# One hybrid decoder layer on 8 cores: own rows fetched once and turned on chip, gains spread by TensorE, last transfer in halves, fewer stores, shorter Newton steps

## The edit

- `own_rows` now has the core's rows once, in 128 partitions: token t's columns by halves in partitions t and 64 + t. It is fetched first, into `x_again`, which stays to the end. TensorE turns it by eight transposes into PSUM and VectorE multiplies the gains in from there; `x_t` and `x_rows` are gone. The sum of squares is taken from the same tile, and a small matmul adds the two halves of each token.
- The constants, `twice` with them, are one transfer at the start.
- The post-norm gains come as one row of 8 KB; TensorE spreads it with a row of ones, after the first half of the output projection, and ScalarE copies it out of PSUM.
- The last transfer of the stream is issued as two of 512 KB, each with its own semaphore.
- The output is stored by two transfers instead of four, and the host puts it in order.
- The last root has Newton steps of two instructions instead of three.
- Tiles start at the allocator's base, and the program is built with a smaller DMA scratch.

```diff
         self.eng, self.sem, self.n = eng, sem, 0
 
+    def also(self, ins):
+        self.n += 1
...
-        x_rows2, _ = place("x_rows2", [P, D], at=at_sq)
         sqs, _ = place("sqs", [P, 2, UNIT], at=at_sq)
-        x_t, _ = place("x_t", [P, KT, T], at=at_ptm)
...
+                if v == len(UNITS) // 2 - 1:
+
+                    sp.dma_start(raw[:, slot, 0, :], stream[v, :, 0, :]).then_inc(raw_in[slot], 16)
+                    sp.dma_start(raw[:, slot, 1, :], stream[v, :, 1, :]).then_inc(last_in, 16)
+                    return
                 sp.dma_start(raw[:, slot, :, :], stream[v]).then_inc(raw_in[slot], 16)
 
-            sp.dma_start(x_t[:, :, :], own_t).then_inc(small_in, 16)
+            sp.dma_start(x_again[:, :, :], own_rows).then_inc(small_in, 16)
             sp.dma_start(nw[:, :], norms).then_inc(small_in, 16)
-            sp.dma_start(cst[:, :], consts[:, P:]).then_inc(small_in, 16)
+            sp.dma_start(cst[:, :], consts).then_inc(small_in, 16)
             for v in range(PAIRS):
                 pair(v)
-            sp.dma_start(x_rows2[:, :], own_rows).then_inc(own_in, 16)
-            sp.dma_start(twice[:, :], consts[:, 0:P]).then_inc(ik_in, 16)
             sp.dma_start(ik_raw[:, :, :], ikw).then_inc(ik_in, 16)
             for v in range(PAIRS, len(UNITS) // 2):
                 pair(v)
                 if ("out", 0, 0) in UNITS[2 * v:2 * v + 2]:
 
                     sp.wait_ge(u_full, 48)
-                    for par in range(2):
-                        half = slice(T * par, T * par + T)
-                        cols = own_rows[half, :].rearrange("t (g s n) -> s t g n", g=2, s=2)[par]
-                        sp.dma_start(x_again[half, :, :], cols).then_inc(again_in, 16)
-                        gains = post_w.rearrange("a (g s n) -> s a g n", g=2, s=2)[par]
-                        sp.dma_start(post_b[half, :, :], gains.broadcast_to([T, 2, GC])).then_inc(again_in, 16)
+                    sp.dma_start(post_row[:, :], post_w).then_inc(post_in, 16)
             for g in range(2):
                 sp.wait_ge(final, g + 1)
-                for par in range(2):
-                    at = WIDTH * g + GC * par
-                    sp.dma_start(out[:, at:at + GC], o_rows[T * par:T * par + T, g, :]).then_inc(stored, 16)
-            sp.wait_ge(stored, 64)
+                sp.dma_start(out[:, g, :], o_rows[:, g, :]).then_inc(stored, 16)
+            sp.wait_ge(stored, 32)
...
             def own_squares():
-                act.wait_ge(own_in, 16)
-                nc.scalar.activation(junk[:, :], x_rows2[:, :], ACT.Square,
+                act.wait_ge(small_in, 48)
+                nc.scalar.activation(junk[:, :, :], x_again[:, :, :], ACT.Square,
                                      accum_out=r_own[:, 1:2]).then_inc(own_sq, 1)
 
+            def gains_spread():
+                for g in range(2):
+                    act.wait_ge(post_full, g + 1)
+                    nc.scalar.activation(post_b[:, g, :], ps[:, KEYS + g, :], ACT.Copy).then_inc(post_ready, 1)
+
+            own_squares()
...
                 if kind == "unit":
                     split(it[1])
-                    if it[1] == 7:
-                        own_squares()
+                    if UNITS[it[1]] == ("out", 0, 15):
+                        gains_spread()
...
+                if u == len(UNITS) - 1:
+                    pe.wait_ge(last_in, 16)
+                    return
...
+            def turn_own():
+
+                pe.wait_ge(small_in, 48)
+                for g in range(2):
+                    for i in range(4):
+                        ins = nc.tensor.transpose(ps[:, SCORES + g, P * i:P * i + P], x_again[:, g, P * i:P * i + P],
+                                                  ident)
+                ins.then_inc(own_turned, 1)
+                pe.wait_ge(own_sq, 1)
+                mm(ps[:, SCORES + 2, 0:1], twice, r_own[:, 1:2], start=True, stop=True).then_inc(own_sum, 1)
+
+            def spread_gains():
+
+                pe.wait_ge(post_in, 16)
+                pe.wait_ge(const_ready, 1)
+                pe.wait_ge(u_ready, 48)
+                for g in range(2):
+                    for par in range(2):
+                        at = WIDTH * g + GC * par
+                        ins = mm(ps[T * par:T * par + T, KEYS + g, :], one_row[0:1, :], post_row[:, at:at + GC],
+                                 start=True, stop=True)
+                    ins.then_inc(post_full, 1)
+
+            turn_own()
...
+                        if what == ("out", 0, 15):
+                            spread_gains()
...
             def own_rows_weighed():
 
                 st.then(V.memset(mark[:, :], 0.0))
-                dve.wait_ge(small_in, 48)
-                V.tensor_tensor(own[:, :, :], x_t[:, :, :], nw[:, 0:KT].unsqueeze(2).to_broadcast([P, KT, T]),
-                                ALU.mult).then_inc(own_ready, 1)
+                dve.wait_ge(own_turned, 1)
+                for g in range(2):
+                    tiles = slice(8 * g, 8 * g + 8)
+                    gains = nw[:, tiles].rearrange("p (s i) -> p i s", s=2)
+                    ins = V.tensor_tensor(own[:, tiles, :].rearrange("p (s i) t -> p i s t", s=2),
+                                          ps[:, SCORES + g, :].rearrange("p (i s t) -> p i s t", i=4, s=2),
+                                          gains.unsqueeze(3).to_broadcast([P, 4, 2, T]), ALU.mult)
+                ins.then_inc(own_ready, 1)
 
             def own_factors():
-                dve.wait_ge(own_sq, 1)
-                st.then(V.tensor_scalar(r_own[:, 1:2], r_own[:, 1:2], 1.0 / D, EPS, ALU.mult, ALU.add))
+                dve.wait_ge(own_sum, 1)
+                st.then(V.tensor_scalar(r_own[:, 1:2], ps[:, SCORES + 2, 0:1], 1.0 / D, EPS, ALU.mult, ALU.add))
                 finish(rsqrt(r_own[:, 1:2], r_own[:, 0:1], r_own[:, 2:3]))
...
             def weigh_rows(g):
 
                 dve.wait_ge(row_sq, g + 1)
-                dve.wait_ge(again_in, 64)
+                dve.wait_ge(post_ready, g + 1)
                 V.tensor_tensor(o_w[:, g, :], ps[:, (ROWS_P + g) % 2, :], post_b[:, g, :],
                                 ALU.mult).then_inc(weighed, 1)
+
+            def row_factors():
+
+                a, y, u, z = [ssq[:, n:n + 1] for n in range(4, 8)]
+                total = ps[:, MISC, 0:1]
+                st.also(V.tensor_scalar(z, total, -0.5 / D, -0.5 * EPS, ALU.mult, ALU.add))
+                st.then(V.tensor_scalar(a, total, 1.0 / D, EPS, ALU.mult, ALU.add))
+                st.then(V.tensor_scalar(u.bitcast(I32), a.bitcast(I32), 1, None, ALU.logical_shift_right))
+                st.then(V.tensor_scalar(y.bitcast(I32), u.bitcast(I32), -1.0, RSQRT_SEED, ALU.mult, ALU.add))
+                for _ in range(3):
+                    st.then(V.tensor_scalar(u, y, y, z, ALU.mult, ALU.mult))
+                    st.then(V.tensor_scalar(y, u, 1.5, y, ALU.add, ALU.mult))
...
-                    st.then(V.tensor_scalar(ssq[:, 4:5], ps[:, MISC, 0:1], 1.0 / D, EPS, ALU.mult, ALU.add))
-
-            finish(rsqrt(ssq[:, 4:5], ssq[:, 5:6], ssq[:, 6:7]))
...
-            "own_t": np.ascontiguousarray(rows.T.reshape(KT, P, T).transpose(1, 0, 2)),
-            "own_rows": np.concatenate([rows, rows]),
+            "own_rows": np.ascontiguousarray(rows.reshape(T, 2, 2, GC).transpose(2, 0, 1, 3).reshape(P, 2, GC)),
...
-    nc = bacc.Bacc("TRN2", target_bir_lowering=False, num_devices=1)
+    nc = bacc.Bacc("TRN2", target_bir_lowering=False, num_devices=1, dynamic_dma_scratch_size=1024)
```

More of the change, by code:

```diff
@@ L350, in __init__ @@
         self.eng, self.sem, self.n = eng, sem, 0
+    def also(self, ins):
+        self.n += 1
+        ins.then_inc(self.sem, 1)
     def then(self, ins):
@@ L355, in then, with build @@
         self.eng.wait_ge(self.sem, self.n)
-def build(nc, stream, own_t, own_rows, consts, norms, ikw, post_w, out):
+def build(nc, stream, own_rows, consts, norms, ikw, post_w, out):
     with ExitStack() as ctx:
-        used_bytes = [16640]
+        used_bytes = [(nc.sbuf_base + 255) // 256 * 256]
         def place(name, shape, dt=F32, at=None):
@@ L408, in build @@
         spared, _ = place("spared", [P, SEQ], F32R, at=at_score)
-        cst, _ = place("cst", [P, P + 4])
+        cst, _ = place("cst", [P, 2 * P + 4])
         ones, _ = place("ones", [P, P])
-        twice, _ = place("twice", [P, P])
+        one_row, _ = place("one_row", [P, T])
+        x_again, _ = place("x_again", [P, 2, GC])
         of_tokens, _ = place("of_tokens", [P, BLOCKS, P], F32R, at=at_idx + 10240)
@@ L423, in build @@
         mark, _ = place("mark", [P, 2])
-        pos, pos_t, logg, nslope, ident = cst[:, 0:1], cst[:, 1:2], cst[:, 2:3], cst[:, 3:4], cst[:, 4:]
+        twice, ident = cst[:, 0:P], cst[:, P + 4:]
+        pos, pos_t, logg, nslope = [cst[:, P + n:P + n + 1] for n in range(4)]
         dist, _ = place("dist", [P, SPAN], at=at_ptr)
```

(39 more changed lines are left out.)

## The computation

```python
def hybrid_layer(x, mem, ...):
    h = rms_norm(x, pre_norm_w)
    z = h @ w_in                                  # one projection, split among all branches
    y_ret = silu(rg) * head_group_norm(retention(rq, rk, rv))
    y_dsa = silu(ag) * dsa_attention(aq, ak, av, iq, ik, iw, top_k=128)
    y_mem = silu(mg) * memory_cross_attention(mq, mem)
    merged = (sigmoid(g_ret) * (y_ret @ w_up_ret) + sigmoid(g_dsa) * (y_dsa @ w_up_dsa)
              + sigmoid(g_mem) * (y_mem @ w_up_mem))
    out = merged @ w_o                            # 2048 x 2048
    return x + rms_norm(out, post_norm_w)
```

## Baseline

| | before |
|---|---|
| time, median of 3 | 681.93 us (681.61 to 683.44) |
| span of the profiled execution, slowest core (5) | 672.8 us |
| spans of the 8 cores | 663.8 to 672.8 us |
| TensorE matmul busy | 590.9 us (88%) |
| VectorE, ScalarE, GpSimd busy | 165.5, 155.4, 61.3 us |
| first matmul starts | 10.27 us |
| one instruction of the last Newton steps, and from one's start to the next | 0.17 us, 0.19 us |
| read from HBM by one core | 217.34 MB, 324 GB/s over the span |

### Its profile

How to read it: one execution, slowest core, us unless ns; L and a number is a source line. 1 busy time by engine, 2 the same in 40 slices (tenths; PEclk the granted TensorE clock), 3 DMA queues, 4 the chain that set the end, 5 groups by cost and what they waited for, 6 DMA issues and landing times.

```text
span 672.8 us, 9685 instructions; the slowest of 8 cores (663.8 to 672.8 us)
## 1 busy us (share of the span) xinstructions
PE 590.9 (88%) x4054; PEld 346.4 (51%) x4054; DVE 165.5 (25%) x306; ACT 155.4 (23%) x246; POOL 61.3 (9%) x46
## 2 busy tenths in 40 slices
PE   3567997999999988999999999999998999875764
PEld 1115864465655556666566655677665557511211
DVE  0142324113432695225100015001322220110102
ACT  0215530112232332233211111124333222100000
POOL 1026620000000000001000000004201000000000
PEclk9787998999999998999999999999999999996998
DMA  8999999999999999999999999999999999999991
GB/s 262 339 339 343 321 307 334 312 332 341 336 340 345 324 343 339 340 335 337 334 340 339 339 335 327 339 332 315 334 334 340 346 341 326 329 339 297 340 342 54
DMA packets 31179, 218.50 MB, mean 325 GB/s; under 512 B 3616, under 2 KB 3872, under 8 KB 4896
## 3 DMA queue, kind: packets, MB, share of 16 engines
q1 hardware_dynamic: 31136, 217.88, 96.8%
HBM read 217.34 MB, written 0.52 MB: 324 GB/s over the span
## 4 chain that ended last, share of the span: by engine, by line
PE 63%; DMA 29%; DVE 5%; SPq 1%; issue 1%; ACT 0%; POOL 0%; DVEq 0%; ACTq 0%
DMA raw<-stream 29%; PE ps L816 25%; PE ps L942 7%; PE ps L921 4%; PE ps L834 4%; PE ps L922 3%; PE ps L923 3%; PE ps L877 3%; PE ps L878 3%; PE ps L879 3%; PE ps L849 3%; DVE score L1352 2%; DVE top L1350 1%; PE ps L951 1%; PE ps L1001 1%
## 5 line engine op out<-in xcount | busy, mean ns | idle before, releaser
L816 PE MATMUL ps<-raw,own 128*64 128x512 f32 x832 | 205.3, 619 | 28.1 <-DMA raw<-stream 28.1
L816 PEld LDWEIGHTS ps<-raw,own 128*64 128x64 f32 x832 | 54.3, 140 | 118.3 <-issue 83.2
L573 POOL TENSOR_TENSOR xl<-raw,xh 128x224 fp32r<-128x224 f32 x24 | 31.5, 1311 | 460.7 <-ACT xh L633 460.7
L834 PEld LDWEIGHTS ps<-raw,q 128*64 128x64 f32 x768 | 44.8, 139 | 37.1 <-issue 19.3
L708 ACT ACTIVATE ut<-ps,nw 128x512 f32<-128x512 f32 (+1 forms) x48 | 29.6, 618 | 136.4 <-PE ps L923 136.4
L1206 DVE SCALAR_TENSOR_TENSOR tr<-ps,nw,tr 128x512 fp32r<-128x512 f32 (+1 forms) x48 | 31.8, 662 | 116.5 <-ACT tr L690 116.0
L680 ACT ACTIVATE kz<-ps 128x512 f32<-128x512 f32 (+1 forms) x48 | 25.3, 526 | 150.1 <-PE ps L834 150.1
L834 PE MATMUL ps<-raw,q 128*64 128x128 f32 x768 | 51.6, 277 | 7.5 <-DMA raw<-stream 7.5
L877 PE MATMUL ps<-xh,tr 128*128 128x256 f32 (+3 forms) x160 | 55.3, 346 | 0.0
L921 PE MATMUL ps<-pt_hi,xh 128*128 128x256 f32 (+3 forms) x160 | 53.3, 333 | 0.6 <-DVE mark L1286 0.6
L942 PE MATMUL ps<-raw,ut 128*64 128x128 f32 x768 | 52.3, 279 | 0.0
(11 more groups left out here) (172 smaller groups left out, 501.6 us busy)
## 6 DMA issues: line engine op xcount, KB each, us to landing
raw<-stream SPq DMA_DIRECT2D x204, 1024.0 KB, 14.1
x_rows<-own_rows SPq DMA_DIRECT2D x1, 1024.0 KB, 23.2
ik_raw<-ikw SPq DMA_DIRECT2D x1, 640.0 KB, 25.2
x_t<-own_t SPq DMA_DIRECT2D x1, 512.0 KB, 3.8
x_again<-own_rows SPq DMA_DIRECT2D x2, 256.0 KB, 15.4
post_b<-post_w SPq DMA_DIRECT2D x2, 256.0 KB, 18.5
out<-o_rows SPq DMA_DIRECT2D x4, 128.0 KB, 2.3
cst<-consts SPq DMA_DIRECT2D x1, 66.0 KB, 4.0
```

The costliest lines, as they stand in the source:

```text
L573: nc.gpsimd.tensor_tensor(lo[:, CUT:], src[:, CUT:], hi[:, CUT:].bitcast(F32), ALU.subtract).then_inc(lo_pool, 1)
L816: ins = mm(ps[T * par:T * par + T, p % 2, :], rows[:, k, :], w[:, GC * par:GC * par + GC], start=k == 0, stop=k == units_of(name) - 1)
L834: ins = mm(ps[rows, KEYS, at:at + P], q_of[m][:, n, :], w[:, P * n:P * n + P], start=n == 0 or n == (2 if m == M else 1), stop=n == 7 or m ...
```

## On the chip

Run time went down by 1.6%.

| | before | after |
|---|---|---|
| time, median of 5 | 681.93 us (681.04 to 683.47) | 669.88 us (668.62 to 671.88, and one of 694.44 that the ratio below leaves out) |
| span of the profiled execution, slowest core | 672.8 us | 666.8 us (its own time 668.62 us) |
| spans of the 8 cores in it | 663.8 to 672.8 us | 657.9 to 666.8 us |
| transfers of the queue q1 | 31136 packets, 217.88 MB | 30386 packets, 215.79 MB |

The ratio is 0.9843, with a 95% interval of 0.9803 to 0.9884: 10.7 us less by the ratio, 12.0 us by the two medians. 673.0 us was predicted, in a range of 670.0 to 677.5; the median lies 0.12 us under its lower end, and the time by the ratio, 671.2 us, inside.

A forecast was written before the change was run, and what follows sets the result against it. It took the weight stream's landing to bound the kernel near both ends, TensorE the middle. 2.2 + 5.1 + 1.0 + 0.5 + 0.6 - 0.5 = 8.9 us less gave 673.0 us, range 670.0 to 677.5.

The forecast's parts named there:

- the shorter root: Last root: Newton steps three instructions shorter at 0.19 us, 0.5 us gained, as the new operand costs a few hundredths.
- The start: Start of the kernel: 1 MB less on the DMA queue, 3.1 us, counted as 2.2 us gained.
- The turn on chip: Before the first matmul: added transposes and multiplies delay it 1 to 3 us, TensorE catches up, about 0.5 us lost.
- The end: Near the end: 1024 KB of transfers shrink to 8 KB, 3.1 us, plus 2.0 us for rate, together 5.1 us gained.
- the poor rate: Stretch 605 to 615 us: 234 and 269 GB/s against 335, 0.8 MB not moved, 2.0 us gained.
- The last transfer in halves: Tail: half of the 1.96 us of matmuls after the last landing runs earlier, 1.0 us gained.
- Two stores less: Output stores at the end: two fewer issues, 0.6 us each, one behind the last result, 0.6 us gained.
- The strongest way to a slower time: Late first matmul at cold clock delays TensorE-bound middle 3 us, cores contend sooner at the end: 683 us; slower 0.02.
- the spreading of the gains by TensorE: A few matmuls in a stretch where TensorE idles, claimed to cost nothing.

## Review

### Why the prediction was right, and which of its terms were not

It said 673.0 us, 8.9 us less than before, from bytes that leave the DMA queue and a shorter tail. The time was 669.88 us, 0.12 us outside of the range, and 10.7 us less by the ratio of 0.9843 (0.9803 to 0.9884), which is 671.2 us and inside. The main cause is the one it named: 2 MB less go through a DMA queue that is never idle. Put back one at a time, the MB at the start cost 2.4 to 3.1 us and the four transfers at the end 4.9 to 6.0 us, 7.3 to 9.1 us of the 10.2 us by which the span of a core with a granted clock of 0.955 or more fell (667.5 to 657.3 us, means on one chip). The step that failed outright is the shorter root, which brought nothing; of the others the sum for the end was right and the rest were mis-sized.

- **The start, 3.1 us of queue time, counted as 2.2 us because the TensorE-bound middle might give some back.** Too small. With 1 MB put back the first matmul of the keys came 3.5 us later and the last one, 480 us on, still 2.8 us later. Where the queue is full and the engine full too, an earlier start is an earlier end: the middle shifts as a whole.
- **The turn on chip, 0.5 us of loss.** There is none to be seen. The first matmul began at 11.02 instead of 10.27 us, and from the third pair on TensorE waited for the stream as before. With the turn in and 1 MB put back at the start, the first matmul of the keys stood at 51.4 us against 51.6 us for the kernel before.
- **The end, 3.1 us for the bytes and 2.0 us for the poor rate, 5.1 us.** The sum was right: with the four transfers back it was 4.9 us by the mean spans and 6.0 us by the stretch from the last up-projection to the last output matmul. Its halves were less so. The same MB in 8 KB packets over all 128 partitions cost 3.8 us by the spans and 4.2 us by that stretch, not 3.1, and the rate stayed at 339 to 352 GB/s where the four transfers brought it down to 188 and 235; that leaves 1.1 us by the spans and 1.8 us by the stretch for their form. The Trainium skill bears on this in "SBUF — State Buffer", section "Door 1: The DMA port swizzle": a transfer to 64 partitions reaches half of the ports that one to 128 does. This case agrees as far as it goes: the output's packets of 2 KB took 137 ns on average in the profiled kernel before, stored from 64 partitions at a time, and 84 ns after, stored from all 128, at the same packet size; but the rows' spacing in memory and the number of transfers changed with it. For the loads the runs don't part packet size and partitions.
- **The last transfer in halves, 1.0 us.** Too large: 0 to 0.5 us. With that transfer whole again the kernel took 665.5 us a core where 666.2 us was the estimate for the changed kernel on that chip (676.4 us less the 10.2 us found on the other). A transfer brings a pair of units, and from the third last pair's first matmul to the last matmul of all it was 7.29 us whole and 6.84 us split, as means of eight cores. Over the last two pairs alone the split gave 0.8 us (4.5 to 3.7 us). The step took the landings ahead of the last as given, and they were not: in the slowest core the last full pair came 3.42 us behind the one before it, with a whole last transfer 2.45 us in a core of that kernel, and as means the split lost 0.3 us there. Why is not settled.
- **Three Newton instructions less, 0.5 us.** Wrong, 0.00 us: 2.30 us from the root's first instruction to the first output row, before and after. The new instructions read per-partition scalars from memory, two in the one and one in the other, and take 0.27 and 0.21 us, against 0.16 us for each of the three they replace: 0.56 us for a step against 0.58 us, and the new root has one instruction of 0.06 us more at its start. The prediction allowed them a few hundredths more; it was five to eleven hundredths each.
- **Two stores less, 0.6 us.** Too small: 1.2 us from the first output row to the end (5.4 to 4.2 us), and 0.3 to 0.4 us more between the longest span and the time, which was never under 2.18 us with four stores and never over 1.94 us with two. One issue of 0.6 us was counted. Both that went had been on the way to the end, and the two that are left take 0.35 instead of 0.58 us each: the last store is issued 1.4 instead of 2.6 us after the first output row begins, and from there to the end it is 2.8 us as before. The stores were not put back alone, so the 0.3 to 0.4 us outside of the span are laid to them by the numbers only.

That the sum came near owes something to luck, for what was too large and what was too small nearly cancelled: 1.0 to 1.5 us for split and Newton steps did not come, and 0.2 to 0.9 us at the start, 0.5 us of cost for the turn and 0.9 us at the stores were left on the table. By the middles of these figures, 2.8 us at the start, 5.4 at the end, 0.2 for the split and 1.5 at the stores make 9.9 us of the 10.7; the rest lies within the scatter. The new tile addresses and the spreading of the gains by TensorE were not tried alone.

The strongest way to a slower time that it named was a late first matmul at a low clock, carried through a TensorE-bound middle, with the cores contending for memory sooner at the end. Its first part is disproved: the start was not delayed beyond 0.75 us, and the first matmul of the keys came at 47.9 instead of 51.6 us on one chip. Its second part, that the middle carries a shift of the start through to the end, is what the put-back MB showed, only that the change shifts the start to earlier. And the bytes saved at the end did bring time: put back, they cost 4.9 us or more.

The two profiled spans, 672.8 and 666.8 us, differ by 6.0 us only, and so do the means of their eight cores, 669.1 and 663.1 us. Cut at four places, these means show why. Up to the first matmul of the keys the kernel after is 2.6 us quicker, from the first matmul of the last up-projection to the last of the output 6.5 us (75.7 to 69.2 us), and behind that 1.2 us: 10.3 us. But from the first to the last matmul of the keys it took 480.4 us against 476.6 us, 3.8 us more, and 0.5 us more up to the last up-projection. Four kernels on one chip, with and without the change, took 481.9 to 483.1 us for that middle, and the kernel after on another chip 475.6 us, so the middle differs by chip and not by the change; on which chips the two profiles were taken is not on record, and why chips differ (676.4 and 667.5 us for the kernel before) is open. The smaller DMA scratch has no part in the gain: alone it left the mean at 676.6 us against 676.4.

### What to carry to other kernels

- Where the DMA queue is full from end to end, price every side transfer at its queue time, wherever it stands, and more if its packets are small and it covers half of the partitions (which of the two counts was not tried); look at GB/s beside the DMA share, for a share of 1.0 hides a poor rate.
- Price a serial chain by the measured length of its instructions, with their kinds of operands, not by their number: fewer and slower instructions can make the same chain.
- Don't subtract two single profiles to size a gain of 1 to 2%; compare runs on one chip, stretch by stretch, and put the parts back one at a time.

### What was not expected of the hardware

- Packets of 2 KB cost 132 to 180 ns of a DMA engine in the transfers of the end, as means of each core of the kernel before, against about 389 ns for 8 KB: 1.4 to 1.9 times as much per byte. Four of these transfers, 1 MB, took as much as all 16 engines for 4.2 to 5.8 us.
- A VectorE instruction on 128x1 elements with two per-partition scalars took 0.27 us, with one such scalar and a constant 0.21 us, one with two constants 0.15 us.
